# Zeroing two factor tiles on VectorE, and a key product between the halves of the N products

## What was changed

The two memsets of G and F are taken from GpSimd, where they stood behind item 1's part of the elimination and waited for projection 27, and are given to VectorE, ahead of its loop, where they wait for projection 23. On TensorE, in items 1 to 4, the second half of the N products moves from behind the first half to behind the first half of the KT by AT products, with its wait.

```diff
--- before.py
+++ after.py
@@ -576,9 +576,6 @@
                                         pattern=[[step, P]], channel_multiplier=cm))
             CONSTS.append(made[0])
             begin(1)
-            pool.wait_ge(pj_mm, 27)
-            pool.memset(G, 0.0).then_inc(f_zero, 1)
-            pool.memset(F, 0.0).then_inc(f_zero, 1)
             for n in range(2, NI):
                 begin(n)
 
@@ -1143,6 +1140,9 @@
             dve.wait_ge(pj_mm, 19)
             blocks_in(0)
             blocks_out(1)
+            dve.wait_ge(pj_mm, 23)
+            dve.memset(G, 0.0).then_inc(f_zero, 1)
+            dve.memset(F, 0.0).then_inc(f_zero, 1)
             dve.wait_ge(cst, CONSTS[2])
             for n, (d, c) in enumerate(ITEMS):
                 nl = n - LAT0
@@ -1707,10 +1707,14 @@
                     if lat(n - 1) and n + 2 < NI:
                         pe.wait_ge(z_sig, 16 * (n + 2) + 8)
                     n_pairs(n + 1, 0)
+
+                def second_n_pairs():
                     if n + 2 < NI:
                         pe.wait_ge(z_sig, 16 * (n + 2) + 16 if lat(n - 1) else 16 * (n + 2) + 8)
                     n_pairs(n + 1, 1)
 
+                if lat(n - 1) and n + 1 < NI:
+                    second_n_pairs()
                 if n:
                     pe.wait_ge(u_ev, 2 * n)
                 if 1 <= n <= LAST0:
@@ -1718,6 +1722,8 @@
                 if 1 <= n and n + 1 < NI and lat(n + 1):
                     pe.wait_ge(bon_ev, n + 1 - LAT0 + 1)
                 pairs(KTn, ATn, 0, 0, q1_mm)
+                if 1 <= n and not lat(n - 1):
+                    second_n_pairs()
                 if lat(n - 1):
                     pe.wait_ge(y_ev, nl)
                 elif n + 2 < NI:
```

## The program it belongs to

```python
def wkv_scan(decay, k, v, kk, a, r, s0, reverse):
    # S_t = S_{t-1} (diag(w_t) - kk_t^T (kk_t * a_t)) + v_t k_t^T ;  y_t = S_t r_t
    def step(s, inp):
        w_t, k_t, v_t, kk_t, a_t = inp[:5]
        sa = jnp.einsum('bhvk,bhk->bhv', s, kk_t)
        s = (s * w_t[:, :, None, :]
             - sa[..., None] * (kk_t * a_t)[:, :, None, :]
             + v_t[..., None] * k_t[:, :, None, :])
        y = None if r is None else jnp.einsum('bhvk,bhk->bhv', s, inp[5])
        return s, y
```

## Baseline

| | |
|---|---|
| time, median of 3 | 1448.03 us (1446.26 to 1448.22) |
| the profiled execution's own time / its span | 1447.68 / 1445.7 us |
| mean granted TensorE clock | 0.937 |
| busy: TensorE, VectorE, ScalarE, GpSimd | 1315.2 (91%), 442.4 (31%), 337.2 (23%), 183.2 us (13%) |
| chain that ended last, by engine | TensorE 63%, DMA 17%, VectorE 6%, GpSimd 6% |

### One profiled run, no edit

One profiled execution on the slowest core, in us unless ns is written; L12 is line 12 of the kernel. 1 busy time (PEld: TensorE's weight loads), 2 busy tenths in 40 slices (PEclk: granted clock), 3 DMA queues, 4 the chain that ended last, 5 costly groups with the idle time before them and its releaser, 6 DMA issues.

```text
span 1445.7 us, 23880 instructions
## 1 busy us (share of the span) xinstructions
PE 1315.2 (91%) x10402; PEld 865.9 (60%) x10402; DVE 442.4 (31%) x909; ACT 337.2 (23%) x608; POOL 183.2 (13%) x403
## 2 busy tenths in 40 slices
PE   6699899998989999989999995989999979999996
PEld 4245446888879999954544442478447854454444
DVE  2501743238997736540000001110142050000003
ACT  4211233448756323221000000121120021000001
POOL 1000026516665440000000000000000000000000
PEclk9899799869999899979999998999999979999999
DMA  9973011000000302839999998994389618999991
GB/s 334 326 272 136 0 53 65 2 2 3 2 3 3 144 19 69 306 103 376 393 394 396 395 394 312 345 386 164 124 294 399 242 54 302 394 393 393 394 396 78
DMA packets 140872, 320.30 MB, mean 222 GB/s; under 512 B 6960, under 2 KB 8288, under 8 KB 140272
## 3 DMA queue, kind: packets, MB, share of 16 engines
q1 hardware_dynamic: 140288, 318.79, 59.7%
q0 software_dynamic: 64, 0.07, 0.1%
q10 hardware_dynamic: 432, 0.14, 0.0%
HBM read 317.94 MB, written 1.05 MB: 221 GB/s over the span
## 4 chain that ended last, share of the span: by engine, by line
PE 63%; DMA 17%; DVE 6%; POOL 6%; SPq 3%; ACT 2%; issue 2%; ACTq 0%; DVEq 0%; POOLq 0%
DMA arena<-in_ex_w_up 12%; PE psum L1959 12%; PE psum L1442 10%; PE psum L1546 4%; PE psum L2034 4%; PE psum L1977 4%; PE psum L2071 4%; POOL arena L334 3%; POOL arena L331 3%; SPq L416 3%; DMA arena<-in_ex_w_down 3%; PE psum L1638 3%; PE psum L1457 3%; PE psum L1933 2%; PE psum L1606 2%
## 5 line engine op out<-in xcount | busy, mean ns | idle before, releaser
L1959 PE MATMUL psum<-arena 128*64 128x512 f32 x1088 | 247.8, 611 | 34.2 <-DMA arena<-in_ex_w_up 18.6
L1959 PEld LDWEIGHTS psum<-arena 128*64 128x64 f32 x1088 | 81.1, 140 | 191.8 <-issue 161.7
L1442 PE MATMUL psum<-arena 128*128 128x512 f32 (+2 forms) x688 | 186.7, 432 | 0.0
L1442 PEld LDWEIGHTS psum<-arena 128*128 128x128 f32 x688 | 111.0, 192 | 70.7 <-issue 66.2
L1977 PE MATMUL psum<-arena 128*64 128x512 f32 x544 | 120.5, 595 | 4.5 <-ACT arena L839 2.3
L1368 DVE TENSOR_TENSOR arena<-arena,psum 128x512 f32<-128x512 f32 x17 | 11.7, 688 | 334.9 <-PE psum L1959 334.9
L331 POOL TENSOR_TENSOR arena<-arena 128x58 f32<-128x58 f32 (+16 forms) x181 | 81.8, 452 | 96.1 <-DVE arena L1116 82.6
L334 POOL TENSOR_TENSOR arena<-arena 128x58 f32<-128x58 f32 (+16 forms) x181 | 84.6, 468 | 14.2
L1977 PEld LDWEIGHTS psum<-arena 128*64 128x64 f32 x544 | 41.5, 137 | 74.3 <-issue 74.3
L1933 PEld LDWEIGHTS psum<-arena 128*128 128x128 f32 x544 | 67.5, 206 | 15.1 <-issue 14.4
L1933 PE MATMUL psum<-arena 128*128 (+1 forms) x544 | 70.7, 292 | 3.3 <-DVE arena L1336 2.9
(11 more groups left out here) (291 smaller groups left out, 1606.2 us busy)
## 6 DMA issues: line engine op xcount, KB each, us to landing
arena<-in_ex_w_gate SPq DMA_DIRECT2D x34, 2048.0 KB, 17.9
arena<-in_ex_w_up SPq DMA_DIRECT2D x34, 2048.0 KB, 19.3
arena<-in_ex_w_down SPq DMA_DIRECT2D x34, 2048.0 KB, 19.0
arena<-in_w_mod SPq DMA_DIRECT2D x24, 2048.0 KB, 11.9
arena<-in_sg_w_in SPq DMA_DIRECT2D x8, 2048.0 KB, 19.7
arena<-in_sg_w_out SPq DMA_DIRECT2D x4, 2048.0 KB, 21.3
arena<-in_rw_wk SPq DMA_DIRECT2D x2, 2048.0 KB, 21.0
arena<-in_rw_wv SPq DMA_DIRECT2D x2, 2048.0 KB, 8.5
```

What stands on the lines that cost most here:

```text
L1442: mm = pe.matmul(dest, lhs(i), rhs(i), start=(i == 0), stop=(i == k - 1))
L1959: mm = pe.matmul(bank(4 + j)[SLOTS * e:SLOTS * e + SLOTS, :], xs[:, k, SLOTS * e:SLOTS * e + SLOTS], w[2 * j + e][:, FFN * k:FFN * k + FFN ...
```

## Timing with the edit

Change in run time: +0.79%.

The changed kernel is slower: 1463.42 us (median of 17 runs, 1450.71 to 1480.83) against 1448.03 us (1443.46 to 1464.29), ratio 1.0079 with a 95% interval of 1.0056 to 1.0102. The forecast was 1431.5 us, so it missed in direction. The profiled execution took 1468.02 us, its span is 1466.1 us and its mean granted clock 0.925, where it was 0.937.

A forecast was written before the change was run, and what follows sets the result against it. Where the change acts first, GpSimd was taken to bound the kernel. From 1448 us, 2.4 us for the hole and 14 us for the clock came off, giving about 1431.5 us, range 1426 to 1442.

The forecast's parts named there:

- GpSimd's zeroing holds item 0: End of item 1's elimination: GpSimd zeroes G and F for 2.7 us, ScalarE waits; moving this to VectorE gains 2.4 us.
- the hole of 2.4 us behind it costs TensorE its clock: TensorE's chain from 279.1 to 309.7 us: without the hole its clock should stay at 1.00, about 14 us less.
- the gain moves along whole: From item 2's blocks, about 16 us earlier, to 420 us, eliminations form one chain that moves whole; expert weights move too.
- The products moved into the 2.4 us wait for ScalarE's sigmoids: Items 1 to 4: 1.9 us of products fill a 2.4 us wait; no delay, no gain, clock maybe kept up.
- The strongest way to be slower: Items 1 to 4: second N products reach VectorE 1.5 us late each, clock falling as before, about 1451 us; slower 0.03.

## Review

### Why the prediction was wrong

The change slowed the kernel by 15.4 us (1463.42 against 1448.03 us, ratio 1.0079, interval 1.0056 to 1.0102) because its new product order leaves TensorE idle close ahead of the merges of items 2 and 3 (the TensorE products that put the inverted blocks together), with too little other work in between. TensorE's granted clock falls from 1.00 to 0.50, 4.8 us ahead of item 2's merges and 1.2 us into item 3's, and stays there for some 30 us while TensorE works on: the two items took 45.2 and 44.4 us in place of 33.6 and 34.0 us. With the order alone changed the kernel took 1469.62 us; with the zeroing alone, 1442.0 us; and with both changes, and useless TensorE products put into the holes ahead of the merges of items 2 to 4 (one extra set in each, three in item 2's last), it took 1443.46 us (the kernel before, beside it, 1449.84 us).

Point by point:

- *GpSimd's zeroing holds item 0, and the hole of 2.4 us behind it costs TensorE its clock: 2.4 and 14 us, about 16 us.* Right in mechanism, too large in size. Item 0 went from 47.0 to 34.9 us, 12.2 us, in the changed kernel, and to 34.6 us with the zeroing moved alone. The hole went with its 2.4 us; the chain behind it went from 30.6 to 20.8 us, 9.8 us and not 14. Its clock had been expected to stay at 1.00: TensorE waited 0.34 and 0.89 us for ScalarE, at 283.8 and 294.5 us, and at 296.7 us the clock fell to 0.50 for 7 us.
- *Late in the recurrence the gain moves along whole.* It did where nothing else happened: with the zeroing alone the later items were as far apart as before. Over the whole program that kernel gained 6.9 us at the median (0.9 to 11.4 by the interval of the ratio), not 12. In its profile 4.1 us were lost ahead of item 0, where the code is the same; see below.
- *The products moved into the 2.4 us wait for ScalarE's sigmoids neither cost nor gain anything; they may keep the clock up, off the chain.* This is the step that failed, and the order alone cost 20.7 us. In item 1, where the wait of 2.4 us was read, the clock did stay up; in items 2 and 3 it fell, and on the chain. The slack was reckoned in time alone, and in time there was slack: in item 2 ScalarE had copied N out at 340.2 us and VectorE took it at 343.0. But those products also had a second role. In the kernel before, 3.7 us of them stood between the hole and the merges, and the clock was back at their end; moving half of them turned the one hole of 3.0 us into three of 1.9, 0.8 and 1.9 us. The clock fell behind the first of these, only 2.1 us of the products stood behind that, and the last hole had nothing behind it but the merges. Once the merges take twice their time, TensorE and no longer the elimination sets the item's length: VectorE stood idle 10.4 us for the item's last products, the bonus sums, and began its part of the elimination behind them, at 379.5 us.
- *The strongest way to be slower: the second halves of the N products reach VectorE late, 1451 us.* The direction came true, the mechanism did not: in item 2 they were there 2.8 us ahead of their use, and the order cost 20.7 us where 6 had been named (four items of 1.5 us, 3 net of the hole's 2.4 us).

The Trainium skill, page "TensorE: Matmul & The Clock Gate", section "Loop structure matters more than you think", says that the loop nest decides whether matmuls stay at the high clock. The trace agrees: the same products in another order ran at 0.68 in place of 0.90 over item 2.

What stays open: item 0 began at 276.27 us in the changed kernel's profile and at 270.61 in that of before. The granted clock between 136 and 184 us was 0.75 against 0.82, ahead of every instruction that the change touches. Over the six profiles the start of item 0 goes with that clock: 0.82 with starts at 270.4 and 270.6 us (zeroing on GpSimd) and 271.5 us (on VectorE), 0.75 with starts at 274.7, 275.6 and 276.3 us (all three on VectorE). So the zeroing's place alone does not set it; why the clock differed is open. Each is one execution, and no run was made to tell chance from cause.

### What to carry to other kernels

Before products are moved into a wait of TensorE, ask where the idle time goes and what follows it. Here idle time ahead of products with slack cost little, and idle time close ahead of a long dependent chain put most of that chain at half clock. So filling part of a hole can be worse than leaving it whole. In a chain that alternates between engines, look at the granted clock under each long TensorE stretch, and not only at the waits.

### What the runs showed of the hardware that was not expected

- Continuous work did not bring the clock back. In the changed kernel TensorE worked with hardly a stop from 342.4 to 372.0 us (29.58 of 29.60 us busy) and the granted clock of that stretch was 0.50 (the 1.2 GHz level); with one extra set of products in each hole of items 2 to 4 it was busy for 50.0 of 50.0 us around item 2's merges, at a mean of 0.56. In the kernel before, the clock was at 0.50 from 345.0 us and back at 1.00 at 348.4 us, at the end of 3.67 us of KT by AT products. What brings it back was not tried apart. The Trainium skill, page "TensorE: Matmul & The Clock Gate", section "What's actually happening", says that "the default state is throttled, and activity releases the throttle"; in these two stretches the trace differs from that: TensorE was busy throughout and the granted clock was 0.50 and 0.56.
- The time became unsteady. The runs of the changed kernel lie between 1450.71 and 1480.83 us (of the kernel before, 15 of 17 lie between 1443.46 and 1450.52 us), those with one extra set of products in each hole between 1442.26 and 1468.84 us, while four runs with the order alone changed gave 1468.16 to 1471.32 us. In steps of 10 to 16 us per item, one item more or less at the low clock is enough for that; this was read from single profiles and not shown run by run.
- Where the merges ran at the full clock, the lengths of items 1, 2 and 3 were the same to 0.1 us (31.9, 33.6 and 34.0 us before, 31.9, 33.6 and 33.9 us with the zeroing alone moved, 31.9, 33.6 and 34.0 us with all holes filled), whatever TensorE was given to do beside the elimination on GpSimd and VectorE.
